# Tail of a one-core diffusion layer with experts: the two expert rows of tiles 1 to 7 summed by TensorE, those of tile 0 by VectorE

## The diff under test

The adds leave GpSimd, whose last instruction is now the memset of marks. VectorE adds the two rows of tile 0. TensorE adds those of tiles 1 to 7: for each half of 512 columns, a product of the first expert row with the identity starts a sum in PSUM and a product of the second adds to it. Three PSUM buffers take turns (main's two and lat as one); from tile 4 on TensorE waits until VectorE has multiplied the tile that had the buffer (semaphore fmul). VectorE multiplies every tile by g2, tiles 1 to 7 out of PSUM. Ahead of the sums TensorE runs forty fp32 products of two 128x128 constants into b7, which nobody reads. ScalarE's mark becomes a root of eps in place of a copy.

```diff
-POOL_G2 = (3, 5)
+WARM = 40
...
+        fin_sum = (main[:, 0, :], main[:, 1, :], lat[:].rearrange("p a n -> p (a n)"))
...
@@ gpsimd
-            for t in range(NT):
-                pool.wait_ge(fin_in[t], 16)
-                y = fin_y[t]
-                pool.tensor_tensor(y[:, 0, :], y[:, 0, :], y[:, 1, :], ALU.add).then_inc(S["fadd"], 1)
-                if t in POOL_G2:
-                    pool.wait_ge(S["fadd"], t + 1)
-                    pool.wait_ge(S["frow_in"], 32)
-                    pool.tensor_tensor(y[:, 0, :], y[:, 0, :], fin_rows[:, 0, :], ALU.mult).then_inc(S["fmul_pool"], 1)
...
@@ tensor
+            for n in range(WARM):
+                pe.matmul(b7[:, 0:P], ones[:], ident[:], start=True, stop=True)
+            pe.wait_ge(S["moe_done_a"], 1)
+            for t in range(1, NT):
+                pe.wait_ge(fin_in[t], 16)
+                if t >= 4:
+                    pe.wait_ge(S["fmul"], t - 2)
+                for h in range(2):
+                    for k in range(TOPK):
+                        mm = pe.matmul(fin_sum[t % 3][:, 512 * h:512 * h + 512], ident[:], fin_y[t][:, k, 512 * h:512 * h + 512],
+                                       start=(k == 0), stop=(k == TOPK - 1))
+                mm.then_inc(S["fadd"], 1)
...
@@ scalar
-            act.activation(std[:, 15:16], ssq[:, 0:1], ACT.Copy).then_inc(S["moe_done_a"], 1)
+            act.activation(std[:, 15:16], eps[:], ACT.Sqrt).then_inc(S["moe_done_a"], 1)
...
@@ vector
             for t in range(NT):
                 y, x = fin_y[t][:, 0, :], fin_x[t // 4][:, t % 4, :]
-                if t in POOL_G2:
-                    dve.wait_ge(S["fmul_pool"], POOL_G2.index(t) + 1)
+                if t == 0:
+                    dve.wait_ge(fin_in[t], 16)
+                    tt(y, y, fin_y[t][:, 1, :], ALU.add)
+                    own.wait()
+                    both = y
                 else:
-                    dve.wait_ge(S["fadd"], t + 1)
-                    tt(y, y, fin_rows[:, 0, :], ALU.mult)
-                    own.wait()
+                    dve.wait_ge(S["fadd"], t)
+                    both = fin_sum[t % 3]
+                dve.tensor_tensor(y, both, fin_rows[:, 0, :], ALU.mult).then_inc(S["fmul"], 1)
+                dve.wait_ge(S["fmul"], t + 1)
                 dve.tensor_tensor(x, x, y, ALU.add).then_inc(S["fsum"], 1)
                 if t:
                     norm(t - 1)
```

More of the change, by code:

```diff
@@ L328, in layer @@
             y_out unit_used hi_done lo_done
-            fx0 fx1 frow_in fadd fmul_pool fsum fsq fstd fout out_done moe_done_a moe_done_p""".split()
+            fx0 fx1 frow_in fadd fmul fsum fsq fstd fout out_done moe_done_a moe_done_p""".split()
         S = {n: sem(n) for n in names}
```

## The program it belongs to

```python
y_assign = jnp.zeros((n_assign, d), yb.dtype).at[order].set(yb[dest])
return jnp.einsum('tkd,tk->td', y_assign.reshape(t_n, TOPK, d), gates)     # two expert rows per token
...
x = x + g2 * hier_moe(m_l, *moe_args).reshape(x.shape)
return rmsnorm(x, final_norm_g)
```

## Where the time went without the edit

| | us |
|---|---|
| three runs, median (lowest, highest) | 1176.63 (1175.49, 1179.51) |
| the profiled execution, its own time | 1175.4 |
| its span | 1173.4 |
| VectorE busy, share of the span | 910.3, 78% |
| TensorE matmuls busy, share | 1039.3, 89% |
| GpSimd busy, share | 288.0, 25% |
| chain that ended last: TensorE, VectorE | 78%, 12% |

### Profiler output for the unedited kernel

How to read it: one execution, slowest core, us unless ns; L and a number is a source line. 1 busy time by engine, 2 the same in 40 slices (tenths; PEclk the granted TensorE clock), 3 DMA queues, 4 the chain that set the end, 5 groups by cost and what they waited for, 6 DMA issues and landing times.

```text
span 1173.4 us, 13622 instructions
## 1 busy us (share of the span) xinstructions
PE 1039.3 (89%) x4760; PEld 832.1 (71%) x4760; DVE 910.3 (78%) x858; ACT 668.2 (57%) x603; POOL 288.0 (25%) x223
## 2 busy tenths in 40 slices
PE   5899899789999799959999999999999999999700
PEld 2476676577887588857888888888888888888500
DVE  2774687788979635576988988988889889889568
ACT  5535778650213021325778778778777787787412
POOL 0030142123422000011432233233233222332173
PEclk9899998899999899958999999999999999999955
DMA  9521112123654433189899999999999999998273
GB/s 336 186 72 42 36 37 73 36 71 115 208 180 179 179 127 125 73 324 397 320 389 377 372 387 369 384 385 368 389 380 379 388 367 390 393 378 320 109 306 125
DMA packets 73867, 295.37 MB, mean 252 GB/s; under 512 B 12678, under 2 KB 47590, under 8 KB 61543
## 3 DMA queue, kind: packets, MB, share of 16 engines
q1 hardware_dynamic: 64328, 278.10, 62.7%
q0 software_dynamic: 9504, 16.80, 3.8%
HBM read 283.33 MB, written 29.36 MB: 266 GB/s over the span
## 4 chain that ended last, share of the span: by engine, by line
PE 78%; DVE 12%; ACT 4%; DMA 3%; issue 2%; POOL 1%; SPq 1%; POOLq 0%; DVEq 0%; ACTq 0%
PE main L751 12%; PE main L752 12%; PE main L753 12%; PE lat L751 10%; PE lat L753 10%; PE lat L752 10%; PE main L1000 2%; PE lat L862 2%; DVE fin_x L1995 2%; PE b L1030 1%; DVE fin_y L1984 1%; PE b L907 1%; DVE fin_y L1383 1%; DMA x_all<-in_x 1%; PE b L765 1%
## 5 line engine op out<-in xcount | busy, mean ns | idle before, releaser
L1672 DVE TENSOR_TENSOR w_lo<-raw,w_hi 128x2048 fp32r<-128x2048 f32 x192 | 428.8, 2288 | 56.0 <-ACT w_hi L1252 56.0
L1252 ACT ACTIVATE w_hi<-raw 128x2048 fp32r<-128x2048 f32 x192 | 356.9, 1912 | 11.2 <-PE lat L753 6.7
L751 PE MATMUL lat<-w_hi,xT_hi 128*128 128x512 f32 x512 | 207.3, 405 | 5.3 <-DVE xT_lo L1893 5.3
L753 PE MATMUL lat<-w_hi,xT_lo 128*128 128x512 f32 x512 | 201.3, 393 | 0.0
L752 PE MATMUL lat<-w_lo,xT_hi 128*128 128x512 f32 x512 | 200.9, 392 | 0.0
L751 PE MATMUL main<-h_hi,ws_hi 128*128 128x512 f32 x320 | 129.7, 405 | 4.5 <-POOL ws_lo L617 4.3
L753 PE MATMUL main<-h_hi,ws_lo 128*128 128x512 f32 x320 | 125.8, 393 | 0.0
L752 PE MATMUL main<-h_lo,ws_hi 128*128 128x512 f32 x320 | 125.7, 393 | 0.0
L751 PEld LDWEIGHTS lat<-w_hi,xT_hi 128*128 128x128 f32 x512 | 97.4, 190 | 32.5 <-DVE w_lo L1672 7.7
L753 PEld LDWEIGHTS lat<-w_hi,xT_lo 128*128 128x128 f32 x512 | 96.8, 189 | 21.2
L752 PEld LDWEIGHTS lat<-w_lo,xT_hi 128*128 128x128 f32 x512 | 97.2, 190 | 18.3
(11 more groups left out here) (287 smaller groups left out, 1677.2 us busy)
## 6 DMA issues: line engine op xcount, KB each, us to landing
raw<-in_exp_w_gate SPq DMA_DIRECT2D x32, 2048.0 KB, 10.6
raw<-in_exp_w_up SPq DMA_DIRECT2D x32, 2048.0 KB, 11.8
raw<-in_exp_w_down SPq DMA_DIRECT2D x32, 2048.0 KB, 11.3
piece<-in_ada_w SPq DMA_DIRECT2D x24, 1024.0 KB, 5.4
piece<-in_w_in SPq DMA_DIRECT2D x10, 1024.0 KB, 5.7
fin_y<-y_d SPq DMA_DIRECT2D x8, 1024.0 KB, 12.2
x_all<-in_x SPq DMA_DIRECT2D x2, 2048.0 KB, 9.8
piece<-in_w_out SPq DMA_DIRECT2D x4, 1024.0 KB, 6.0
```

Of the source, the lines that this page charges most:

```text
L751: pe.matmul(out_ap, a[0], b[0], start=first, stop=False)
L753: return pe.matmul(out_ap, a[1], b[0], start=False, stop=last)
L1252: act.activation(w_hi[k][:], raw[c.slot][:, UNIT * hf:UNIT * hf + UNIT], ACT.Copy).then_inc(S["hi_done"], 1)
L1672: dve.tensor_tensor(w_lo[k][:], raw[c.slot][:, UNIT * hf:UNIT * hf + UNIT], w_hi[k][:], ALU.subtract)\
```

## Measured

Change in run time: -1.1%.

The kernel after the change takes 1164.84 us (median of four runs, 1163.23 to 1165.54) against 1177.07 us before (1175.49 to 1179.51): a ratio of 0.9892, with a 95% interval of 0.9878 to 0.9907, or 12.2 us won. The profiled execution took 1164.6 us with a span of 1162.8.

The account below looks back on a forecast made before the run. VectorE's stretch after the last expert was taken as the bound. Tile 1's multiplication at 1129.1 plus 31.2 ends the span at 1160.3 against 1173.4: gain 13.1, so 1176.6 - 13.1 = 1163.5 us, range 1160.5 to 1168 (0.83).

Parts of the forecast that it names:

- What bounds it, and GpSimd as the reason: Tail after the last expert: VectorE alone bounds 46 us; GpSimd's work stretches its operations from 1.2-1.3 to 3.2-3.4 us.
- The reading of the stretches: Tail: VectorE does three operations in 5 us at DMA share 0.12, seven at 0.36, so slowness follows GpSimd, not DMA.
- The undisturbed cycle: VectorE's tail: multiply, add, reciprocal and scale take 3.79 us a tile when GpSimd is at rest.
- X + 31.2: End of span: X, the start of tile 1's multiplication, put at 1129.1, plus 6 x 3.79 + 8.5 us.
- The product out of PSUM: VectorE's multiplication of tiles 1 to 7: reading PSUM adds nothing; the skill's figure would add 0.45 us over seven.
- TensorE's products and the clock: Fillers and sums: 3.44 us a tile at 2.4 GHz, 7.1 at 1.2; clock back after 4.4 us, fillers end at 1125.5.
- Rivals 1 and 2: TensorE's clock low through all fillers, 1172.5 us, chance 0.09; or low to the end, 1193.2 us, chance 0.04.
- rival 2: TensorE's sums: clock stays low to the end, tile 7's sum ready at 1181.5, 1193.2 us; chance 0.04.
- Tile 1 has landed by then: Loads at the fillers' end, 1125.5: tile 1 is already in, a tile landing every 2.5 us or so.
- TensorE goes from the fillers into the additions without a pause: TensorE before tile 1's sum: no wait after the fillers' end at 1125.5, so the sum is done at 1129.1.
- Rival 3: TensorE stops for its code once inside the fillers or tile 1: X at 1132.5, 1166.9 us; chance 0.09.
- The small edits: Tile 0's work hidden by 3.7 us idle, ScalarE's 1.28 us table load by 2.2 us slack; PSUM buffer wait costs nothing.

Follow-up runs that it names:

- e3: The changed kernel with ten 128x1024 additions on unneeded buffers put on GpSimd from tile 0's landing on: 1176.41 us, ratio 0.9997 to the kernel before.
- e4: The changed kernel with all eight sums on VectorE and only the fillers on TensorE: 1169.33 us, ratio 0.9934 to the kernel before.
- e9: The changed kernel with nine fillers of 128x512 in place of forty of 128x128: 1163.41 us, ratio 0.9885 to the kernel before.
- e11: The e3 kernel with VectorE's product written back into PSUM, so the addition of x has one operand there: 1172.98 us, ratio 0.9963 to the kernel before.
- e7: The changed kernel with a fifth fp32 product per tile on TensorE, into a bank nobody reads: 1166.46 us, ratio 0.9914 to the kernel before.
- e1: The changed kernel without its forty fillers: 1165.33 us, ratio 0.9907 to the kernel before.
- e6: The changed kernel with twenty fillers instead of forty: 1164.74 us, ratio 0.9888 to the kernel before.

## Looking back

### Why the prediction was right, and where it missed

- **What bounds it, and GpSimd as the reason.** Right: with GpSimd at rest VectorE worked at 1.22 to 1.29 us, e3 took the gain away by GpSimd alone, and e4 gives some 8 of the 13 us to its removal. The reading of the stretches (GpSimd's busy time, not the DMA share) holds; what it lacked is that VectorE waits only with both operands in SBUF, and the prediction had no use for that since GpSimd does nothing in the changed kernel.
- **The undisturbed cycle.** X + 31.2 with 3.79 us a tile: measured 3.79 for all six, and from X = 1131.54 to the end of the span 31.3.
- **The product out of PSUM.** I added nothing, and it took 1.218 us against 1.224 from SBUF. The prediction's other estimate, 0.45 us more for the seven, did not come.
- **TensorE's products and the clock.** A tile took 3.43 us (3.44 predicted). On the before's scale of time, 2.1 us earlier, the fillers began at 1114.2 as predicted; ten of them were slow, the low level lasted 4.4 us, and they ended near 1125.5 (1125.5). That 4.4 was met so well is in part luck: in the other kernels with fillers the low level lasted 3.4 (e9) to 4.4 us (e11) from the first of them on. Rivals 1 and 2 are out by the granted clock; e7 shows, at the high level, that VectorE is held back tile by tile, as rival 2 had it, once a tile costs TensorE more than 3.79 us.
- **The step that missed: "Tile 1 has landed by then", with "TensorE goes from the fillers into the additions without a pause".** Its first ground, that a tile lands every 2.5 us, did not hold: tile 1 came 3.75 us behind tile 0, and TensorE stood for 0.28 us. X was 1131.54 - 2.1 = 1129.4 instead of 1129.1. The size is small because the fillers themselves ended only 0.28 us before tile 1 was there; had they ended sooner, up to the whole 1.2 us would have shown. The runs show what goes with it, a fetch of code in the middle of the loads, whose time follows the number of products on TensorE. Rival 3 looked for such a fetch as a stop of TensorE; there was no stop, and the price lay in a load. Nor was the packet alone in it: from the eviction to tile 0's first operation it was 13.70 us and not the 13.35 of the kernel before, and 0.35 us sooner tile 1 would have been there when the fillers ended. The Trainium skill (Runtime: NRT & Kernel Launch, section "Instruction fetch mechanics") says that a sequencer fetches its code ahead in blocks of 16 KiB through a DMA queue of its own; the packet of 0.02 MB and the products without a gap agree.
- **The small edits.** ScalarE's table load ended at 1115.97, 2.9 us ahead of GpSimd's mark at 1118.83: hidden, as said. Tile 0 was done 3.73 us ahead of tile 1's sum (3.7). No wait for a PSUM buffer was seen.
- **The sum.** 13.1 us predicted; 12.7 in the tail of the two traces (0.3 of the difference is TensorE's stand ahead of tile 1), 13.0 from tile 0's first operation on, 12.2 between the medians. That the 13.0 comes so near is in part luck. From that operation to X it is 7.47 us in the prediction (1129.1 - 1121.63) and 7.47 in the trace (1131.54 - 1124.07), but made up otherwise: the fillers end 3.49 us behind it instead of 3.87, and the stand of 0.28 and a sum 0.10 longer fill the gap. Of the 1.3 us between 1163.5 and 1164.84, 0.4 come from the median of before, 1177.07 with one run more instead of 1176.63, 0.4 from the tail, and 0.5 lie within the spread of the runs.
- **What the prediction did not ask.** Whether the fillers are worth having: by the traces, from tile 0's first operation on, 0.7 us (e1 against after), and nine wide ones 1.8 (e1 against e9). The times alone tell neither from nothing: the intervals of the three ratios overlap.

### What to carry to other kernels

Where one operation shows two durations in a trace, look at who else is at work in the slow stretch, price the change with the undisturbed stretch of the same trace, and test it by giving the suspected engine idle work of the same kind. Two operands from SBUF beside a GpSimd that reads SBUF is what made VectorE wait here; to take work off GpSimd, or to bring one operand from PSUM, both cure it. By the traces here, if not by the times, fillers that hold TensorE's clock up are better few and wide, and end where the data lands: they are code that is fetched (forty in the middle of the loads, nine behind them), and behind the pause of 3.7 us in e6 the clock fell again.

### What was not expected of the hardware

- A VectorE operation with one operand in PSUM is not held up by GpSimd (1.21 us beside it), one with both in SBUF is (2.1 to 3.4 us in e3); memsets on GpSimd, 1.0 us each, hold up neither.
- One 16 KB packet of code that moves while 1 MB loads are under way (0.92 us) goes with a last part 1.2 us later for the first load to land behind it and for those queued behind that one.
- The granted clock of TensorE fell again in e6 behind a pause of 3.7 us, with 20 fillers ahead of it; in after and e9, with pauses of 0.3 and 0.5 us, it stayed up. The length of the pause alone does not decide: in e11 it fell behind one of 2.06 us (the sum that starts at 1147.45 took 5.37 us), and in e3 it stayed up behind one of 2.92 us (the sum at 1147.73 took 3.67).
